# Two 1 MB transfers and two semaphores for each 2 MB weight piece

**Profiler page.** How to read it: one execution, slowest core, us unless ns; L and a number is a source line. 1 busy time by engine, 2 the same in 40 slices (tenths; PEclk the granted TensorE clock), 3 DMA queues, 4 the chain that set the end, 5 groups by cost and what they waited for, 6 DMA issues and landing times.

```text
span 1367.2 us, 26192 instructions
## 1 busy us (share of the span) xinstructions
PE 1054.8 (77%) x10613; PEld 632.5 (46%) x10614; DVE 396.4 (29%) x1146; ACT 190.7 (14%) x391; POOL 6.7 (0%) x16
## 2 busy tenths in 40 slices
PE   4799898697887657469679999899976666656665
PEld 1368435364554324336347544566643334324332
DVE  0347626222212212112150242722322212212213
ACT  1012212111211001001020321221110111001100
POOL 0000000000000000000000000000000000000000
PEclk9799898999999988789889999699997888898887
DMA  9966849899999999999997326448799999999995
GB/s 391 421 235 238 334 158 383 365 428 429 429 429 429 428 427 428 425 426 428 427 424 290 141 81 247 185 186 347 316 429 429 428 429 429 428 428 428 429 427 241
DMA packets 35530, 492.14 MB, mean 360 GB/s; under 512 B 4160, under 2 KB 4348, under 8 KB 5908
## 3 DMA queue, kind: packets, MB, share of 16 engines
q1 hardware_dynamic: 33840, 486.39, 85.0%
q0 software_dynamic: 1024, 3.26, 0.6%
q10 hardware_dynamic: 612, 1.70, 0.3%
HBM read 490.29 MB, written 1.05 MB: 359 GB/s over the span
## 4 chain that ended last, share of the span: by engine, by line
DMA 43%; PE 42%; DVE 8%; issue 5%; ACT 2%; SPq 0%; DVEq 0%; ACTq 0%
DMA ring<-in_moe_gu 41%; PE bank L820 12%; PE bankacc L577 4%; PE bank L560 4%; PE bank L841 4%; PE bankacc L589 3%; PE bank L577 3%; PE bank L795 2%; DMA ring<-in_ada_w 2%; PE bank L805 1%; PE bank L589 1%; DVE hbuf L1199 1%; PE bankacc L812 1%; PE bank L533 1%; DVE hbuf L1189 1%
## 5 line engine op out<-in xcount | busy, mean ns | idle before, releaser
L820 PE MATMUL bank<-ring,hTb 128*32 128x256 f32 x4096 | 302.1, 445 | 208.1 <-DMA ring<-in_moe_gu 138.1
L820 PEld LDWEIGHTS bank<-ring,hTb 128*32 128x32 f32 x4096 | 145.5, 124 | 334.5 <-DMA ring<-in_moe_gu 161.4
L1516 DVE TENSOR_TENSOR RA<-RA,bank 128x128 f32<-128x128 f32 x71 | 27.2, 383 | 491.5 <-ACT RA L1099 491.5
L841 PE MATMUL bank<-ring,RA 128*32 128x256 f32 x2272 | 145.3, 398 | 29.7 <-DMA ring<-in_moe_w_down 24.7
L841 PEld LDWEIGHTS bank<-ring,RA 128*32 128x32 f32 x2272 | 74.5, 113 | 87.2 <-DMA ring<-in_moe_w_down 33.7
L1528 DVE SCALAR_TENSOR_TENSOR RA<-RB,small 128x256 f32<-128x256 f32 x71 | 34.4, 485 | 212.4 <-PE bank L841 212.4
L812 PE MATMUL bankacc<-RB,RA 32*128 32x256 f32 x1168 | 89.9, 424 | 2.0 <-DVE RA L1531 2.0
L795 PE MATMUL bank<-hTb,hbuf 128*128 128x96 f32 x704 | 86.8, 283 | 4.4 <-DVE hTb L1474 4.4
L795 PEld LDWEIGHTS bank<-hTb,hbuf 128*128 128x128 f32 x704 | 83.2, 197 | 12.4 <-issue 7.0
L1099 ACT ACTIVATE RA<-bank 128x128 f32<-128x128 f32 x71 | 19.7, 277 | 468.5 <-PE bank L820 468.5
L812 PEld LDWEIGHTS bankacc<-RB,RA 32*128 32x128 f32 x1168 | 57.0, 200 | 41.7 <-issue 39.0
(11 more groups left out here) (292 smaller groups left out, 836.7 us busy)
## 6 DMA issues: line engine op xcount, KB each, us to landing
ring<-in_moe_gu SPq DMA_DIRECT2D x128, 2048.0 KB, 39.6
ring<-in_moe_w_down SPq DMA_DIRECT2D x64, 2048.0 KB, 38.6
ring<-in_ada_w SPq DMA_DIRECT2D x24, 2048.0 KB, 15.1
ring<-in_in_w SPq DMA_DIRECT2D x11, 2048.0 KB, 30.1
ring<-in_out_w SPq DMA_DIRECT2D x4, 2048.0 KB, 8.9
gam<-in_norms POOLq DMA_DIRECT2D x5, 512.0 KB, 11.6
xs<-in_x ACTq DMA_DIRECT2D x2, 512.0 KB, 25.0
out_x<-xs SPq DMA_DIRECT2D x2, 512.0 KB, 2.6
```

Source lines behind the costliest of these rows:

```text
L820: last = mm(bank[5][32 * j:32 * j + 32, 0:2 * P], tokens[:, KC // 2 * i + k, :], w[i][:, :, k, P * j:P * j + P], start=(i + k == 0), stop= ...
L841: last = mm(bank[6][32 * j:32 * j + 32, 0:256], HID[:, f, :], w[2][:, f, 256 * j:256 * j + 256], start=(f == 0), stop=(f == FC - 1))
L1516: v.tensor_tensor(HP.rearrange("p (k i) -> p k i", k=FC), SIL.rearrange(split, k=FC), bank[5][:, P:2 * P].rearrange(split, k=FC), ALU.mult ...
```

**Starting point.**

| | before |
|---|---|
| median of the runs | 1369.28 us |
| profiled execution, its own time | 1369.08 us |
| its span in the profile | 1367.2 us |
| granted TensorE clock, mean | 0.888 |
| PE busy | 1054.8 us (77%) |
| PE weight load busy | 632.5 us (46%) |
| VectorE busy / ScalarE busy | 396.4 us (29%) / 190.7 us (14%) |
| read from HBM | 490.29 MB, 359 GB/s over the span |

**Task.**

```python
for l in range(2):
    sh1, sc1, g1, sh2, sc2, g2 = split(silu(c) @ ada_w[l] + ada_b[l], 6)
    h = rms_norm(x, norm_mix[l]) * (1 + sc1) + sh1
    x = x + g1 * mixer(h, w_in, ..., w_out)          # hybrid, then mLSTM
    h = rms_norm(x, norm_ffn[l]) * (1 + sc2) + sh2
    # top-1 of 4 groups, top-2 of its 8 experts; each expert e, for its tokens:
    #   (silu(h @ w_gate[e]) * (h @ w_up[e])) @ w_down[e]
    # w_gate, w_up: 1024 x 512; w_down: 512 x 1024
    x = x + g2 * hier_moe(h, ...)
```

**Modification.** Every piece is loaded by two transfers, the first and the second half of each partition's row, the first counting on a new semaphore `slot_half`, the second on `slot_full`. The expert's matmuls wait for the half that they read. For all other pieces TensorE waits for both semaphores ahead of the first matmul. So that a half holds whole input chunks, the gate/up pieces are laid out in HBM with chunk `k` outside and gate/up `w` inside (before: `w` outside). The down piece had this order already.

```diff
         slot_full = [sem(f"slot_full{i}") for i in range(NS)]
+        slot_half = [sem(f"slot_half{i}") for i in range(NS)]
...
-                dst = ring[s][:, 0:rows * cols]
-                if rows > 1:
-                    dst = dst.rearrange("p (k n) -> p k n", k=rows)
-                sp.dma_start(dst, src).then_inc(slot_full[s], 16)
+                half = rows * cols // 2
+                for i in range(2):
+                    sp.dma_start(ring[s][:, half * i:half * i + half], src[:, half * i:half * i + half]).then_inc((slot_half, slot_full)[i][s], 16)
...
-                        src = moe_w_down[l, bass.ds(e, 1)].rearrange("a (p k) n -> p (a k) n", k=FC)
+                        src = moe_w_down[l, bass.ds(e, 1)].rearrange("a (p k) n -> (a p) (k n)", k=FC)
...
             def landed(piece):
                 n = at[piece]
+                pe.wait_ge(slot_half[n % NS], 16 * (n // NS + 1))
                 pe.wait_ge(slot_full[n % NS], 16 * (n // NS + 1))
...
                     for i in range(2):
-                        landed_expert(i)
                         for k in range(KC // 2):
+                            if k % 2 == 0:
+                                landed_expert(i, k // 2)
                             for j in range(FC):
...
-                    landed_expert(2)
                     pe.wait_ge(rows_copied, l + 1)
                     pe.wait_ge(hid_ready[l], v + 1)
                     for f in range(FC):
+                        if f % 2 == 0:
+                            landed_expert(2, f // 2)
                         for j in range(4):
...
-                    w = [s.rearrange("p (w k n) -> p w k n", w=2, k=KC // 2) for s in slots[:2]]
+                    w = [s.rearrange("p (k w n) -> p w k n", w=2, k=KC // 2) for s in slots[:2]]
...
-                    def landed_expert(j):
+                    def landed_expert(j, half):
                         n = n0 + 3 * u + j
-                        pe.wait_ge(slot_full[n % NS], 16 * (n // NS + 1) + 16 * turn)
+                        pe.wait_ge((slot_half, slot_full)[half][n % NS], 16 * (n // NS + 1) + 16 * turn)
...
-        "moe_gu": np.stack(both, 0).transpose(1, 2, 4, 3, 0, 5, 6).reshape(DEPTH, NE, 2, P, SLOT),
+        "moe_gu": np.stack(both, 0).transpose(1, 2, 4, 3, 5, 0, 6).reshape(DEPTH, NE, 2, P, SLOT),
```

**Outcome.** Slower: a run takes 8.4% more time than it did.

| | before | after |
|---|---|---|
| median | 1375.6 us (4 runs) | 1489.68 us (1485.66 to 1492.65, 4 runs) |
| ratio | | 1.0844, 95% interval 1.0764 to 1.0924 |
| profiled execution, own time / span | 1369.08 / 1367.2 us | 1487.93 / 1486.0 us |
| granted TensorE clock, mean | 0.888 | 0.862 |
| PE busy | 1054.8 us | 1086.3 us |

What follows compares the result with a forecast made beforehand. The prediction took the weight transfers, with the 16 DMA engines full, to bound both expert stages. It summed 1369.3 - 5 (shorter stage tails) + 4 (lost transfer rate) = 1368 us, range 1359 to 1382.

Steps and rivals of the forecast that it cites:

- The weight transfers set the pace in both expert stages: Both layers' expert stages: full DMA engines at 427 to 429 GB/s, not TensorE, bound the time; 14.7 us per expert.
- The 5 us from the two tails: Ends of both layers' expert stages: last expert's matmuls start 2.4 us earlier on a first half; 5 us less in all.
- The cost of rate: Weight queue, 192 expert pieces: nearly doubled packets, now 8 KB, and doubled completions cost 0.4% of rate, 4 us.
- the way in which the prediction saw the kernel slower: 192 expert pieces: completions, packets or alternate 8 KB reads cost 0.1 us more each, 20 us; slower by over 1%: chance 0.17.

**Why the prediction was wrong.**

The prediction was 1368 us, between 1359 and 1382, with 78% on a change within 1%. The kernel took 1489.68 us.

**The main cause was in no term of the sum.** The change puts two waits ahead of one matmul for each piece outside the expert loops. The second wait is an instruction of its own, and 22 of them move layer 0's expert loop in TensorE's program. There its 1,678 instructions (107 KB) no longer stay in the engine's instruction memory from turn to turn: they are fetched again in all nine turns behind the first, nine packets of 16 KB each time, where the kernel before refetched one turn. In such a turn TensorE stopped for 6.9 to 11.2 us at the jump back and once or twice more for 4.4 to 6.1 us. "Issue" idle on the gate/up matmuls grew from 53.6 to 192.1 us in that stage, and slots came free late, so the weight transfers fell from 427 to between 298 and 365 GB/s over 100 us stretches. The kernel before with 22 harmless instructions at its start and nothing else took 1499.59 us, 9.4% more. The complete change with those waits folded into matmuls took 1376.03 us, a ratio of 1.0019 (0.9968 to 1.007) to the kernel before. The shift is thus worth about 1489.7 - 1376.0 = 114 us, and the rest of the change as a whole nothing that can be measured.

**"The weight transfers set the pace in both expert stages" failed for layer 0.** It read the kernel before rightly, but took for granted that TensorE keeps its slack, and put the supply of TensorE's own program at nothing. About 21 us of stops in a turn of some 44 us can be absorbed once (the kernel before did so from 566.8 us on, at 419 to 428 GB/s), but not in nine turns running: those took 55 us each on average, 280.1 to 721.1 us for eight. In the list of waits the sign was there: 53.6 us of "issue" with stops of up to 11.8 us stood in layer 0's stage before the change, and the prediction has no term for them.

**The 5 us from the two tails did not show.** The prediction read TensorE's start at 1346.99 us as the landing of the last gate/up piece, and held that with halves it would begin 2.4 us earlier. The row itself said "3.82 <-issue". With the halves in place and the program unmoved the last expert's matmuls again went 11, stop, 53, with 4.65 us put down to issue. In both traces an instruction packet starts 1.2 to 2.2 us after the stop begins, and TensorE goes on 1.6 and 1.4 us behind its end. So it most likely waits for instructions that are used there for the first time; no run took that wait away. Layer 0 ends alike in the kernel before: a stop of 6.1 us from 676.4 us, with a packet at 680.0. Doubled transfers without half waits gave a ratio of 1.0081 (1.0044 to 1.0119) to the kernel before, and with them 1.0019 (0.9968 to 1.007), each against its own set of runs: a gain of about half a per cent from the half waits is neither shown nor excluded.

**The cost of rate had the right mechanism and too small a size.** It was put at 0.4%, 4 us. The full engines went at 422 instead of 428.5 GB/s, 1.5%; a 2.097 MB piece takes 4.97 instead of 4.89 us, over 192 pieces about 14 us. Measured: 0.81% (11 us) with the doubled transfers alone, 0.85% (12 us) with single transfers of 8 KB packets. The size of the packet is the cause, not the second completion. This was also the way in which the prediction saw the kernel slower, at 1384 us, with 0.1 us more for each piece; 0.08 us is what came of it, and that is a tenth of what happened.

**A rival that fell: SyncE.** SyncE, which issues the transfers, is now held at many issues. The chain of waits after the change has, for layer 1 (start us, us, what):

```profile
1199.54 6.11 SPq L390
...
1208.01 1.99 SPq L390
1210.19 2.00 SPq L390
```

and the median from issue to landing fell from 39.6 to 10.8 us, which looks like a starved queue. But those 2 and 6 us holds stand where the engines are full at 422 GB/s, 119 of them in layer 1's stage, with 9 to 12 transfers unfinished ahead of nearly all. In layer 0's stage, where the rate dips, there is one: few transfers are queued, since TensorE gives slots back late. The kernel with the doubled transfers alone has the holds in both stages and takes 1379.29 us.

The Trainium skill, "Runtime: NRT & Kernel Launch", section "Instruction fetch mechanics", gives TensorE an instruction memory of 128 KiB, 2,048 instructions, refilled in 16 KiB blocks of 256. The sizes of the packets agree, and so does a loop of 107 KB that runs without a packet in eight of nine turns (layer 0 before the change) or in all (layer 1). The same section says that the memory is only two 16 KiB lines and that a taken branch out of them forces a fetch; TensorE's trace in the kernel before doesn't agree, as its 107 KB loops jumped back without one. It also calls the cost of a block border mostly hidden; here, beside full weight queues, a turn of nine refetched blocks cost TensorE three stops, 21 us together in the turn that starts at 509 us.

What stays open is the rule, but the places narrow it. A loop of 1,678 instructions touches seven or eight blocks of 256, by where it begins. The loops that begin at instruction 1,995 (layer 0), 6,112, 6,134, 6,141 and 6,375 (layer 1) were never refetched. Those at 1,893 (layer 0) and 6,236 (layer 1) were refetched in all nine turns. Those at 1,871 and 2,127, which are 256 apart, were refetched in one turn, and in three in one execution. Counted so, seven blocks for the first kind and eight for the other two come out with one common offset between the program's start and a block border, anything from 53 to 117. The offset is fitted and no run tested it, and why eight blocks were refetched in one turn at one place and in nine at another is not shown.

**What to carry to other kernels.**

A loop that nearly fills an engine's instruction memory is a resource with a cliff. Any edit ahead of it, even a wait that is always met, can move it over the edge, as 22 instructions did here; so compare the instruction queue's packet count and the "issue" idle of the engine (here 43 packets against 115, and stops of 7 to 11 us at the jump back) before explaining a result by the edit itself. When a change is to be judged, first undo its shift (fold the waits into matmuls, or pad to a multiple of a block) and run the kernel before with the same shift alone.

**What the runs showed of the hardware.**

- 22 instructions more on TensorE, all idle waits, cost 9.4% (1499.59 against 1369.43 us); 256 more together with the whole change cost 1.9%.
- A refetched turn of a 107 KB loop moved nine instruction packets of 16 KB. It stopped TensorE for 6.9 to 11.2 us at the jump back and once or twice more for 4.4 to 6.1 us, though one packet takes about 1 us. Where one packet ends a stop, TensorE mostly goes on 1.2 to 1.6 us behind it.
- One such turn in the kernel before left the weight engines full at 419 to 428 GB/s; nine in a row brought them to 298 to 365 GB/s.
- 16 DMA engines moved 428.5 GB/s with 16 KB packets and 422 GB/s with 8 KB packets, whether a transfer was 1 or 2 MB.
- With 1 MB transfers of 128 rows SyncE was held for 2.0 or 6.1 us at an issue once 9 to 12 of them were unfinished; at full rate this cost nothing.
